# Two attention stages and the combine step of a mixture of experts: scores one unit ahead instead of two, a filler matmul, and expert rows scattered plain and weighted at the end

## The chip, the core and the metric

The kernel runs on one core of one Trainium2 chip. The metric is device time in microseconds (us) of one execution, lower is better. Two kernels are compared on the same chip by the ratio of their times.

## What is computed

The reference is a small two-block network over 512 latent tokens (and 256 context tokens in the first block) of width 1024, all in fp32. Cut to the parts that the change touches:

```python
def attend(q, k, v):                      # first block: 8 heads, 512 queries, 768 keys
    s = jnp.einsum('bqhd,bkhd->bhqk', q, k).astype(F32) * MLA_SCALE
    p = jax.nn.softmax(s, axis=-1).astype(v.dtype)
    return jnp.einsum('bhqk,bkhd->bqhd', p, v)
...
        scores = jnp.einsum('bqkgd,bskd->bkgqs', qblk, k).astype(jnp.float32) * scale
        p = jax.nn.softmax(scores, axis=-1).astype(v.dtype)   # second block: 8 heads of 64, 512 keys
...
    for e in range(N_EXPERTS):            # 16 experts, each token goes to 2 of them
        y_e = (jax.nn.silu(t @ w1[e]) * (t @ w3[e])) @ w2[e]
        out = out + combine[:, e:e + 1] * y_e
```

The block's output is x plus that sum, and it is the output of the kernel.

## The kernel before

Ten stages run one after the other, each a block of five instruction streams (TensorE, ScalarE, VectorE, GpSimd, SyncE) held together by semaphores; a barrier stands between stages. An fp32 matmul is done as three matmuls of rounded parts: ScalarE writes the high part, VectorE subtracts it to get the low part, and `three_passes` (L303 to L305) multiplies high by high, high by low and low by high. Three stages matter here.

**Two attention stages** share the function `attention`. The first has 768 keys ("MLA"), the second 512 ("GQA"; called with `SSD_HEADS`). The work is cut into 32 units u, one for each head and block of 128 queries. For each unit

- TensorE computes the scores into PSUM (L2283: 10 matmuls in MLA, 3 in GQA),
- VectorE finds the row peaks (`find_peak`: reduce L2360, scale L2361),
- ScalarE takes the exponential with its row sum (`raise_`, L2326, an ACTIVATE and a read of the accumulator),
- VectorE normalises (L2379 reciprocal, L2380 multiply; semaphore `normed`),
- TensorE transposes the probabilities (L2311, 6 or 4 transposes),
- ScalarE and VectorE split the result in high and low parts (`high` L2333, `low` L2366; semaphore `t_kept`),
- and TensorE multiplies by the values, half a pair of units at a time (`value`, 9 or 6 matmuls at L303 to L305); for every second unit ScalarE and VectorE split the output (L2338, L2372).

Each engine runs its list in order. `rooms.ahead` says how many units the scores and the peak search run ahead of the rest. Before, it is 2: in turn u TensorE does score(u+2), value, waits for `normed` of u, and transposes u; ScalarE does high(u-1), then raise(u+1); VectorE does normalise(u), low(u-1), (out_low), and find_peak(u+2).

**The experts stage** (`experts`) turns x into rows by token (`x_tok`), routes, and works off 23 tiles of 128 slots. In before, SyncE writes `x_tok` into the output at the start (L3362), and the share of each slot is computed on VectorE (`shares`, called after the second chunk), turned into slot order by 16 small matmul rows on TensorE in the first tile (L3497), and copied by VectorE (`slot_share`). For each tile GpSimd gathers token rows, TensorE runs the two projections over weights that stream in 1 MB chunks, ScalarE copies the result out scaled by the share (L3578), and GpSimd scatters the rows with addition onto the output in HBM (L3414). Each scatter waits for the one before. The last thing in the program is SyncE's wait for the last scatter (L3378).

## Time and profile before

| what | value |
|---|---|
| median of 3 runs (lowest, highest) | 3093.87 us (3091.11, 3112.75) |
| the profiled execution's own time | 3093.87 us |
| its span in the profile | 3092.1 us |
| TensorE matmul busy | 2848.7 us (92% of the span) |
| VectorE busy | 1723.5 us (56%) |
| ScalarE busy | 1214.7 us (39%) |
| GpSimd busy | 181.8 us (6%) |
| HBM read, written | 356.47 MB, 16.25 MB |

Times are from one profiled execution, in us from the start of its span, which is 1.8 us shorter than the execution's own time. MLA attention runs from about 1468 to 1595, GQA attention from about 2328 to 2416, and the experts stage from 2601 to the end. PE is TensorE (PEld its weight loads), DVE VectorE, ACT ScalarE, POOL GpSimd, SP SyncE. Busy time of PE is modelled and is no measure of how near it is to its peak.

### The profile page before, as it was taken

What the parts mean: (1) busy time and instruction counts of PE and PEld (TensorE: products, weight loads), DVE (VectorE), ACT (ScalarE), POOL (GpSimd) and SP (SyncE); (2) the same over time, 40 slices, a digit from 0 to 9 for tenths busy, and PEclk for the clock granted to TensorE, in tenths of its full rate; (3) what the DMA queues carried; (4) which work ended last, traced back from release to release, by engine and by line L of the source; (5) the groups of instructions that cost most, each with busy time, mean ns of one, the idle gap of its engine ahead of it and who ended that gap; (6) DMA issues with size and microseconds to landing.
All of it is one profiled execution on the core that took longest, in us unless ns stands there. A gap on an engine that the chain in (4) does not pass through costs nothing. (4 is left out here: it accounts for less than half of the span.)

```text
span 3092.1 us, 37662 instructions
## 1 busy us (share of the span) xinstructions
PE 2848.7 (92%) x14114; PEld 2310.5 (75%) x14114; DVE 1723.5 (56%) x2450; ACT 1214.7 (39%) x1621; POOL 181.8 (6%) x160
## 2 busy tenths in 40 slices
PE   7999989799999999897999999989978989899998
PEld 4854877688888888785877887867755677777776
DVE  3754643635667453526754433352258664788887
ACT  4210322324232242423434443243425422477776
POOL 0000001100011000000000000000000100122221
PEclk9999989899999999999999999989988998999999
DMA  6500320021345242112012221212200024799996
GB/s 248 163 26 6 123 96 2 28 95 69 116 142 177 68 158 96 59 34 58 1 48 89 95 95 68 95 62 82 88 15 1 1 68 164 268 363 359 356 351 221
DMA packets 79468, 359.71 MB, mean 116 GB/s; under 512 B 13554, under 2 KB 18451, under 8 KB 54772
## 3 DMA queue, kind: packets, MB, share of 16 engines
q1 hardware_dynamic: 61204, 307.74, 27.8%
q0 software_dynamic: 18144, 50.36, 5.3%
q8 instruction: 76, 1.25, 0.2%
q14 instruction: 44, 0.36, 0.0%
HBM read 356.47 MB, written 16.25 MB: 121 GB/s over the span
## 5 line engine op out<-in xcount | busy, mean ns | idle before, releaser
L303 PE MATMUL ps<-rounded,rounded 128*128 128x512 f32 (+1 forms) x3540 | 1301.3, 368 | 126.9 <-DVEq L1090 17.3
L304 PE MATMUL ps<-rounded,rounded 128*128 128x512 f32 (+1 forms) x3540 | 1282.1, 362 | 0.0
L305 PE MATMUL ps<-rounded,rounded 128*128 128x512 f32 (+1 forms) x3540 | 1280.0, 362 | 0.0
L303 PEld LDWEIGHTS ps<-rounded,rounded 128*128 128x128 f32 x3540 | 677.7, 191 | 266.1 <-issue 76.5
L305 PEld LDWEIGHTS ps<-rounded,rounded 128*128 128x128 f32 x3540 | 677.2, 191 | 102.7
L304 PEld LDWEIGHTS ps<-rounded,rounded 128*128 128x128 f32 x3540 | 678.0, 192 | 96.5
L282 DVE TENSOR_TENSOR rounded<-work,rounded 128x1024 fp32r<-128x1024 f32 (+3 forms) x224 | 306.1, 1369 | 743.8 <-ACT rounded L278 743.3
L278 ACT CAST rounded<-work 128x1024 fp32r<-128x1024 f32 (+3 forms) x224 | 260.5, 1165 | 708.5 <-PE ps L305 601.8
L3716 DVE TENSOR_TENSOR rounded<-work,rounded 128x2048 fp32r<-128x2048 f32 x138 | 309.8, 2285 | 70.9 <-ACT rounded L3536 70.9
L3536 ACT CAST rounded<-work 128x2048 fp32r<-128x2048 f32 x138 | 258.9, 1912 | 74.0 <-PE ps L305 74.0
L289 PE MATMUL ps<-cst 128*128 128x256 f32 x562 | 156.1, 439 | 36.3 <-PEq L169 36.3
L289 PEld LDWEIGHTS ps<-cst 128*128 128x128 f32 x562 | 122.8, 224 | 63.5 <-issue 43.5
L278 ACT ACT_TABLE_LOAD x34 | 43.6, 1283 | 192.9 <-PE ps L305 184.3
L493 DVE SCALAR_TENSOR_TENSOR work<-work,silu_c 128x256 f32<-128x256 f32 x224 | 103.6, 483 | 12.9 <-DMA work<-in_ada_w 7.1
L2283 PE MATMUL ps<-rounded,rounded 128*128 128x256 f32 (+2 forms) x416 | 96.7, 372 | 5.6 <-PEq L169 5.1
L1173 ACT ACTIVATE work<-work 128x768 f32<-128x768 f32 (+1 forms) x44 | 32.5, 739 | 126.5 <-DVE work L1208 126.5
L2333 ACT CAST rounded<-ps 128x768 fp32r<-128x768 f32 (+1 forms) x64 | 44.4, 694 | 94.1 <-PE ps L2311 94.1
L3414 POOL DMA_INDIRECT out_x<-h,whole x23 | 60.1, 2614 | 349.2 <-ACT h L3578 334.5
L1086 DVE SCALAR_TENSOR_TENSOR work<-ps,vec,work 128x255 f32<-128x255 f32 (+3 forms) x116 | 72.4, 653 | 13.9 <-ACT work L1056 9.9
L2283 PEld LDWEIGHTS ps<-rounded,rounded 128*128 128x128 f32 (+1 forms) x416 | 64.1, 193 | 19.6 <-issue 12.3
L1486 PE MATMUL ps<-work 128*128 128x512 f32 x160 | 71.2, 603 | 0.0
L918 DVE SCALAR_TENSOR_TENSOR work<-work,silu_c 128x512 f32<-128x512 f32 x98 | 67.7, 745 | 6.0 <-DMA work<-in_ada_w 4.2
(509 smaller groups left out, 2488.8 us busy)
## 6 DMA issues: line engine op xcount, KB each, us to landing
work<-in_moe SPq DMA_DIRECT2D x138, 1024.0 KB, 8.2
work<-in_ffn_up SPq DMA_DIRECT2D x44, 1024.0 KB, 4.8
work<-in_ada_w POOLq DMA_DIRECT2D x80, 512.0 KB, 4.1
work<-in_ffn_down SPq DMA_DIRECT2D x66, 512.0 KB, 3.4
work<-in_ada_w SPq DMA_DIRECT2D x4, 2048.0 KB, 25.4
work<-in_w_out SPq DMA_DIRECT2D x16, 512.0 KB, 3.5
work<-in_w_gates SPq DMA_DIRECT2D x16, 512.0 KB, 3.4
work<-in_w_in_hy SPq DMA_DIRECT2D x12, 512.0 KB, 4.5
```

Source lines behind the costliest of these rows:

```text
L278: self.k.nc.scalar.copy(self.parts[s][0], self.raw[s]).then_inc(self.rounded[s], 1)
L282: self.k.nc.vector.tensor_tensor(self.parts[s][1], self.raw[s], self.high_plain[s], ALU.subtract).then_inc(self.ready[s], 1)
L289: k.nc.tensor.matmul(k.bank(bank, 2 * P), k.const("ident"), k.cst[:, 0:2 * P], start=True, stop=True)
L303: k.nc.tensor.matmul(out, sh, mh, start=start, stop=False, **more)
L304: k.nc.tensor.matmul(out, sh, ml, start=False, stop=False, **more)
L305: return k.nc.tensor.matmul(out, sl, mh, start=False, stop=stop, **more)
L493: done = self.k.nc.vector.scalar_tensor_tensor(out=total, in0=tile, scalar=by, in1=total, op0=ALU.mult, op1=ALU.add)
L1086: nc.vector.scalar_tensor_tensor(out=out, in0=k.pair(p)[:, lo + o:hi + o], scalar=k.col(conv_w, n + tiles * (o + taps // 2)), in1=out, op0 ...
L1486: last = nc.tensor.matmul(bank(group, part), tab[part][:, a, n * P:(n + 1) * P], src[:, a, :], start=a == 0, stop=a == count - 1)
L2283: last = nc.tensor.matmul(scores(u)[:, t0 - lo:t0 - lo + n], queries, keys, start=i == 0, stop=i == len(products) - 1)
L3536: nc.scalar.copy(ring.parts[:, c % ring.SPLIT, 0, :], ring.raw[c % ring.RAW]).then_inc(ring.rounded, 1)
L3716: V.tensor_tensor(ring.parts[:, s, 1, :], ring.raw[c % ring.RAW], ring.plain[:, s, 0, :], ALU.subtract).then_inc(ring.ready, 1)
```

## The change

It has three parts.

1. `rooms.ahead` is 1 in both attention stages. ScalarE's list is written so that it stays as it was (it now raises u+ahead where it raised u+ahead-1). In turn u TensorE now does score(u+1) and VectorE find_peak(u+1).
2. In GQA a filler matmul (128x256, its result is not used) stands on TensorE ahead of each wait for `normed`.
3. In the experts stage the rows are no longer scaled when they are copied out. GpSimd scatters them plain into a new HBM tensor `y_rows` of 1024 rows (one for each token and choice), with no wait for the scatter before. The early store of `x_tok` and the 16 matmul rows for the shares go away. At the end SyncE waits for all scatters, loads `y_rows` back in 8 pieces of 512 KB, VectorE does x + share * y in 8 instructions, and SyncE stores the output in 4 pieces.

```diff
+        self.y_rows = nc.dram_tensor("y_rows", (2 * LAT, D), F32, kind="Internal").ap()
...
+        self.back_in = [ctx.enter_context(nc.semaphore(f"back_in{s}")) for s in range(8)]
...
                 if u >= 2:
                     value(u // 2 - 1, u % 2)
+                if rooms.idle_bank is not None:
+                    nc.tensor.matmul(rooms.idle_bank[:, 0:2 * P], k.const("ident"), k.cst[:, 0:2 * P], start=True, stop=True)
                 pe.wait_ge(normed, u + 1)
...
-            for u in range(ahead - 1):
+            for u in range(ahead):
                 raise_(u)
...
-                if u + ahead - 1 < n_units:
-                    raise_(u + ahead - 1)
+                if u + ahead < n_units:
+                    raise_(u + ahead)
...
-    rooms = AttentionRooms(probs, turned, [k.pair(0), k.pair(1)], [k.pair(2)], [k.bank(6), k.bank(7)], 2)
+    rooms = AttentionRooms(probs, turned, [k.pair(0), k.pair(1)], [k.pair(2)], [k.bank(6), k.bank(7)], 1)
...
-    rooms = AttentionRooms(probs, turned, [k.bank(b) for b in range(3)], [k.bank(4), k.bank(5)], [k.bank(6), k.bank(7)], 2)
+    rooms = AttentionRooms(probs, turned, [k.bank(b) for b in range(3)], [k.bank(4), k.bank(5)], [k.bank(6), k.bank(7)], 2, k.bank(3))
...
+    back = [k.plain(WORK_AT + j * 4 * D, 4, D) for j in range(2)]
...
-            for a in range(4):
-                for kept in tok_kept:
-                    sp.wait_ge(kept, a + 1)
-                sp.dma_start(out[a * P:(a + 1) * P, :], x_tok[:, a, :]).then_inc(delivered, 16)
...
             for b in range(2):
                 sp.wait_ge(scattered[b], 16 * ((EXPERT_TILES + 1 - b) // 2))
+            sp.wait_ge(ring.used, n_chunks)
+            for a in range(4):
+                for j in range(2):
+                    row = j * LAT + a * P
+                    sp.dma_start(back[j][:, a, :], k.y_rows[row:row + P, :]).then_inc(k.back_in[2 * a + j], 16)
+            for a in range(4):
+                sp.wait_ge(added, a + 1)
+                sp.dma_start(out[a * P:(a + 1) * P, :], x_tok[:, a, :]).then_inc(delivered, 16)
             sp.wait_ge(delivered, 64)
...
                 pool.wait_ge(y_kept, 2 * t + 2)
-                if t:
-                    pool.wait_ge(scattered[(t - 1) % 2], 16 * ((t + 1) // 2))
-                else:
-                    pool.wait_ge(delivered, 64)
-                pool.indirect_dma_start(out, bass.IndirectOffsetOnAxis(ap=row_of_slot[:, t:t + 1], axis=0), y[t % 2], None,
-                                        bounds_check=LAT - 1, oob_is_err=False, compute_op=ALU.add).then_inc(scattered[t % 2], 16)
+                pool.indirect_dma_start(k.y_rows, bass.IndirectOffsetOnAxis(ap=to_row[:, t:t + 1], axis=0), y[t % 2], None,
+                                        bounds_check=2 * LAT - 1, oob_is_err=False).then_inc(scattered[t % 2], 16)
...
-                        if t == 0 and pair == 0:
-                            pe.wait_ge(shared, 1)
-                            for c8 in range(8):
-                                last = nc.tensor.matmul(k.bank(4, EXPERT_TILES), at_pos[:, c8, :], at_tile[0][:, c8, :],
-                                                        start=c8 == 0, stop=c8 == 7)
-                            last.then_inc(share_listed, 1)
...
-                        nc.scalar.activation(y[(t - 1) % 2][:, half * 512:(half + 1) * 512], k.bank(4 + half), ACT.Copy,
-                                             scale=slot_share[:, t - 1:t]).then_inc(y_kept, 1)
+                        nc.scalar.copy(y[(t - 1) % 2][:, half * 512:(half + 1) * 512], k.bank(4 + half)).then_inc(y_kept, 1)
...
-            V.tensor_copy(row_of_slot, off).then_inc(indexed, 1)
+            link(V.tensor_copy(to_row, ids))
+            V.tensor_copy(from_row, off).then_inc(indexed, 1)
...
-            low(0, 2)
-            shares()
-            low(2, 1)
+            low(0, ring.SPLIT)
             for half in range(2):
                 seen_part(0, half)
-            low(3, 1)
...
+                if t == 3:
+                    shares()
...
+            for a in range(4):
+                for j, share in enumerate((p1, p2)):
+                    dve.wait_ge(k.back_in[2 * a + j], 16)
+                    put = V.scalar_tensor_tensor(out=x_tok[:, a, :], in0=back[j][:, a, :], scalar=share[:, a:a + 1],
+                                                 in1=x_tok[:, a, :], op0=ALU.mult, op1=ALU.add)
+                    if j == 0:
+                        link(put)
+                put.then_inc(added, 1)
```

What stands in a row at three places. First VectorE at the start of MLA attention (row is the room of the statistics, x that of the probabilities), before:

```order
L2353 UNCONDITIONAL_BRANCH
L2360 TENSOR_REDUCE row<-ps 128x1
L2361 TENSOR_SCALAR row<-row 128x1
L2360 TENSOR_REDUCE row<-ps 128x1
L2361 TENSOR_SCALAR row<-row 128x1
L2379 RECIPROCAL row<-row 128x1
L2380 TENSOR_SCALAR x<-x,row 128x3x256
L2360 TENSOR_REDUCE row<-ps 128x1
L2361 TENSOR_SCALAR row<-row 128x1
```

and in the changed kernel (its lines stand 4 higher here):

```order
L2357 UNCONDITIONAL_BRANCH
L2364 TENSOR_REDUCE row<-ps 128x1
L2365 TENSOR_SCALAR row<-row 128x1
L2383 RECIPROCAL row<-row 128x1
L2384 TENSOR_SCALAR x<-x,row 128x3x256
L2364 TENSOR_REDUCE row<-ps 128x1
L2365 TENSOR_SCALAR row<-row 128x1
L2383 RECIPROCAL row<-row 128x1
L2384 TENSOR_SCALAR x<-x,row 128x3x256
```

One peak search instead of two stands ahead of the first normalise. From there on the kinds of instructions follow each other as before, but each peak search belongs to the next unit and not to the one after it.

Second, TensorE at the start of GQA attention (the rounded rooms hold the parts of queries and keys, work the probabilities, cst the identity), before:

```order
L2283 MATMUL ps<-rounded_13312_11743,rounded_8192_11741 128x512
L2283 MATMUL ps<-rounded_14336_11744,rounded_8192_11741 128x512
L2283 MATMUL ps<-rounded_13312_11743,rounded_10240_11742 128x512
L2311 MATMUL ps<-cst,work 128x128 x4
L2283 MATMUL ps<-rounded_13312_11743,rounded_8192_11741 128x512
L2283 MATMUL ps<-rounded_14336_11744,rounded_8192_11741 128x512
```

and in the changed kernel:

```order
L2285 MATMUL ps<-rounded_13312_11743,rounded_8192_11741 128x512
L2285 MATMUL ps<-rounded_14336_11744,rounded_8192_11741 128x512
L2285 MATMUL ps<-rounded_13312_11743,rounded_10240_11742 128x512
L2310 MATMUL ps<-cst 128x256
L2315 MATMUL ps<-cst,work 128x128 x4
L2285 MATMUL ps<-rounded_13312_11743,rounded_8192_11741 128x512
```

The filler at L2310 stands between the last matmul of each turn and its transposes. It waits for nothing.

Third, SyncE at the end of the program, before:

```order
L3374 TENSOR_LOAD whole [waits odd_7]
L3374 ISA x2
L3375 ISA
L3375 DMA work<-in_moe 128x2048
L169 UNCONDITIONAL_BRANCH [waits odd_38,odd_50,odd_49]
```

and in the changed kernel:

```order
L3377 DMA work<-in_moe 128x2048
L3384 DMA work<-y_rows 128x1024 [waits odd_8,odd_48,odd_47]
L3384 DMA work<-y_rows 128x1024 x7
L3387 DMA out_x<-h 128x1024 [waits odd_37] x4
L171 UNCONDITIONAL_BRANCH [waits odd_38]
```

Eight loads and four stores now stand behind the wait for the scatters (odd_48 and odd_47) and for the last use of the weights (odd_8); each store waits for VectorE (odd_37).

## Rows read from the trace of the kernel before

**Rows 1.** Windows: stretch, its us, busy us (x instructions) of PE, PEld, DVE, ACT, POOL; clock, DMA, GB/s

```profile
1480.00:1580.00 100.00, 97.99 (x682) 87.50 (x681) 81.09 (x150) 49.76 (x96) 0.00 (x0) 1.00 0.00 1
2328.00:2340.00 12.00, 11.63 (x33) 7.98 (x33) 7.74 (x20) 5.37 (x11) 0.00 (x0) 0.50 0.00 1
2340.00:2408.00 68.00, 61.32 (x352) 44.74 (x351) 58.62 (x145) 38.83 (x94) 0.00 (x0) 1.00 0.00 1
2412.00:2424.00 12.00, 8.22 (x66) 7.17 (x65) 7.47 (x28) 6.47 (x16) 0.00 (x0) 1.00 0.00 0
2700.00:3000.00 300.00, 287.84 (x1345) 235.49 (x1344) 252.72 (x161) 226.02 (x193) 65.13 (x32) 1.00 0.98 358
```

**Rows 2.** Timeline of MLA attention, DVE and ACT: start, us, instruction, idle time before it

```profile
1540.77 0.75 DVE L2380 TENSOR_SCALAR x<-x,row 128x768 f32<-128x768 f32 x1
...
1544.18 0.15 DVE L2379 RECIPROCAL row<-row 128x1 f32<-128x1 f32 x1
1544.37 0.75 DVE L2380 TENSOR_SCALAR x<-x,row 128x768 f32<-128x768 f32 x1
...
1545.68 0.96 DVE L2366 TENSOR_TENSOR rounded<-ps,rounded 128x768 fp32r<-128x768 f32 x1 [0.56 <-ACT rounded L2333]
1545.81 0.92 ACT L2326 ACTIVATE x<-ps,row 128x768 f32<-128x768 f32 x1
...
1546.56 0.41 DVE L2372 TENSOR_TENSOR rounded<-ps,rounded 128x256 fp32r<-128x256 f32 x1
1546.61 0.21 ACT L2326 ACTIVATION_READ_ACCUMULATOR x<-ps,row 128x1 f32 x1
...
1546.89 0.94 DVE L2360 TENSOR_REDUCE row<-ps 128x1 f32<-128x768 f32 x1
...
1547.87 0.15 DVE L2361 TENSOR_SCALAR row<-row 128x1 f32<-128x1 f32 x1
...
1548.13 0.75 DVE L2380 TENSOR_SCALAR x<-x,row 128x768 f32<-128x768 f32 x1
```

**Rows 3.** Timeline of GQA attention, DVE and ACT

```profile
2357.67 0.49 DVE L2380 TENSOR_SCALAR work<-work,row 128x512 f32<-128x512 f32 x1
...
2358.34 0.69 DVE L2366 TENSOR_TENSOR rounded<-ps,rounded 128x512 fp32r<-128x512 f32 x1 [0.18 <-ACT rounded L2333]
...
2358.72 0.69 ACT L2326 ACTIVATE work<-ps,row 128x512 f32<-128x512 f32 x1
...
2359.06 0.43 DVE L2372 TENSOR_TENSOR rounded<-ps,rounded 64x256 fp32r<-64x256 f32 x1
...
2359.52 0.69 DVE L2360 TENSOR_REDUCE row<-ps 128x1 f32<-128x512 f32 x1
...
2360.24 0.15 DVE L2361 TENSOR_SCALAR row<-row 128x1 f32<-128x1 f32 x1
...
2362.74 0.49 DVE L2380 TENSOR_SCALAR work<-work,row 128x512 f32<-128x512 f32 x1
```

**Rows 4.** Timeline of the experts stage, PE: matmuls of the filler's kind and size

```profile
2623.76 3.70 PE L289 MATMUL ps<-cst 128*128 128x256 f32 x16
```

**Rows 5.** Experts stage: L3610 (ns min/median/max), DMA issues, SyncE's and GpSimd's lines

```profile
L3610 DVE SCALAR_TENSOR_TENSOR h<-h,work x4: 1277/1278/1286, 2622.3 to 2632.1; 128x1024 f32<-128x1024 f32 x4
...
work<-in_w_out SPq DMA_DIRECT2D x16, 512.0 KB, 3.5
...
2602.12 3.04 SPq L3358 DMA_DIRECT2D work<-in_moe  x6
...
L3362 SPq DMA_DIRECT2D out_x<-h x4: 379/416/434, 2605.3 to 2606.8; - x4
...
DMA to landing us min/median/max: 17.0/18.1/20.6
...
3086.47 1.55 POOL L3414 DMA_INDIRECT out_x<-h,whole  x1 [6.36 <-ACT h L3578]
```

**Rows 6.** Timeline of the first expert tile, PE

```profile
2652.39 1.86 PE L3497 MATMUL ps<-work 128*128 128x23 f32 x16
```

More of the change, by code:

```diff
@@ L2227, with __init__ @@
 class AttentionRooms:
-    def __init__(self, probs, turned, score_banks, turn_banks, out_banks, ahead):
-        self.probs, self.turned = probs, turned
+    def __init__(self, probs, turned, score_banks, turn_banks, out_banks, ahead, idle_bank=None):
+        self.probs, self.turned, self.idle_bank = probs, turned, idle_bank
         self.score_banks, self.turn_banks, self.out_banks, self.ahead = score_banks, turn_banks, out_banks, ahead
@@ L3658, in shares @@
                 link(V.tensor_tensor(p2, p1, gap, ALU.mult))
-                for j, share in enumerate((p1, p2)):
-                    mine = at_tile[0][:, 4 * j:4 * j + 4, :]
-                    last = V.tensor_tensor(mine, mine, share.unsqueeze(2).to_broadcast([P, 4, EXPERT_TILES]), ALU.mult)
-                last.then_inc(shared, 1)
             dve.wait_ge(summed, 1)
```

20 lines of the change are left out of this document (7 added, 13 removed).

## The prediction

> **What bounds the kernel now.** I read the windows first, then the timelines of the two attention stages with VectorE and ScalarE side by side, then the end of the experts stage. The windows [rows 1] show three different limits. In MLA attention TensorE is 98% busy and VectorE 81%: TensorE sets the pace. In GQA attention TensorE shows 61.3 us of 68 and VectorE 58.6: neither is full, the two pass work back and forth. In the experts stage TensorE is at 287.8 of 300 us while the DMA share is 0.98.
>
> The timelines say who waits for whom. In MLA two units (a pair) take 1548.13 - 1540.77 = 7.36 us [rows 2], and VectorE stands idle 0.56 us ahead of low (L2366), waiting for ScalarE's copy of a transposed block. Its peak search does not wait for anything, and the exponential at 1545.81 starts before the peak search of that turn (1546.89) has begun: it works on a peak found one turn earlier. That is what running two ahead buys. In GQA a pair takes 2362.74 - 2357.67 = 5.07 us [rows 3], with 0.18 us of waiting in front of L2366, and again the exponential (2358.72) starts ahead of the search (2359.52).
>
> **Part 1, ahead = 1.** ScalarE's list does not change: raise(u+1) in turn u. VectorE's list has the same kinds of instructions, but the search in turn u is now for u+1, the very unit whose exponential ScalarE wants next, and VectorE's next instruction, the reciprocal of u+1, needs that exponential. So VectorE and ScalarE close a loop with no slack in it: normalise(u), low(u-1), search(u+1), then raise(u+1) with VectorE idle, then normalise(u+1). VectorE has nothing to do in the meantime, as everything behind the reciprocal on its list waits too. The period of a unit becomes the length of this loop, unless TensorE is longer still.
>
> In MLA, start to start [rows 2]: reciprocal to multiply 1544.37 - 1544.18 = 0.19; multiply 0.75 less the 0.08 by which a next instruction starts early (L2366 has 0.96 but its follower comes after 0.88) = 0.67; low 0.88; reduce 1547.87 - 1546.89 = 0.98; scale 0.15; ScalarE's exponential and the read of its sum, 1546.61 + 0.21 - 1545.81 = 1.01; two handovers between engines at 0.04 each, the gap that the rows show between the reciprocal's end (1544.33) and the multiply = 0.08. Sum 3.96 us. Every second unit also has the output's low part, 1546.89 - 1546.56 = 0.33: 4.29 us. A pair: 8.25 us against 7.36, so +0.89, times 16 pairs = 14.2. If the overlaps of 0.08 do not hold in the new rhythm, the pair is some 0.3 longer and the sum 19; if a handover is partly hidden, 12. I take +15. TensorE's own work per pair is what fills 7.36 us now, so it fits under 8.25 with 0.9 us of new idle time.
>
> In GQA [rows 3]: 0.19 (from MLA, the same one-column operation); multiply 0.49 - 0.08 = 0.41; low 0.69 - 0.08 = 0.61; reduce 2360.24 - 2359.52 = 0.72; scale 0.15; exponential 0.69 + 0.09 for the read, as in MLA, = 0.78; handovers 0.08. Sum 2.94. Every second unit has low at 2359.06 - 2358.34 = 0.72 and the output part at 2359.52 - 2359.06 = 0.46 in place of 0.61: 3.51. A pair: 6.45 us against 5.07, +1.38, times 16 = 22. GQA loses more because before it did not have TensorE's long work to cover the same chain. Ends: if ScalarE's high(u-1), which now starts as the reciprocal does, is late for low, another 0.2 a unit, 28; if the loop overlaps better, 18. I take +22.
>
> **Part 2, the filler.** Sixteen matmuls of this kind take 3.70 us, 0.23 each [rows 4], at the full clock. TensorE's busy time in GQA is 0.90 of 5.07, or 4.6 us a pair [rows 1]; two fillers make it 5.0, under the loop's 6.45. It stands in front of a wait for `normed` that now comes late, so its 32 x 0.23 = 7 us are hidden: I price it at 0. If that cover were gone it would cost up to 7 us. It also keeps TensorE from lying idle in the gaps. At the start of the stage (2328 to 2340) the granted clock is 0.50, the 1.2 GHz level [rows 1], and there a filler costs twice as much and TensorE is the longer side; that is two or three units, at most 1.5 us, inside my rounding. After that the clock is 1.00, and the stretch behind the stage, where TensorE is busy 8.2 of 12 us, still shows 1.00 [rows 1]. The new GQA stage has 5.0 of 6.45, 78%, so I keep the full clock.
>
> **Part 3, experts.** In the steady tiles nothing on the path changes: TensorE and VectorE have the same lists, ScalarE's copy loses a scale, and GpSimd's scatter loses a wait that nobody else is behind. The scatter moves the same rows. Gain there: 0 (bound below under the rivals).
>
> At the opening 16 small matmuls go, 1.86 us on TensorE [rows 6]. The next tile then waits for VectorE's chunks, which do not come earlier, so between 0 and 1.9 us are gained. I take -1. The shares move to tile 3, five operations on four columns behind which VectorE has idle time in each tile.
>
> At the end all of it is new and exposed. Before, the program ends when the scatter issued at 3086.47 has landed [rows 5]. Now that landing only starts a sequence. SyncE issues 8 loads of 0.5 MB; a single transfer of this size takes 3.5 us to landing [rows 5]. VectorE then has 8 operations of the form of L3610, 1.28 us each [rows 5], 10.2 us, one behind the other as loads come in, and the last store adds 3.5: 3.5 + 10.2 + 3.5 = 17.2 if VectorE is the slower side. By bytes: 12 transfers make 6 MB. The nearest piece of the trace is the opening, six loads of 1 MB from 2602.12 and behind them four stores of 0.5 MB issued until 2606.8 that land 17.0 to 20.6 us after issue: 8 MB in 21.7 to 25.3 us [rows 5], so 16.3 to 19 us for 6 MB. Both ways agree; I take 17.5, with 15 and 21.5 as ends (loads and stores flowing faster than in the opening; or VectorE and the queue each held up by the other).
>
> The Trainium skill ("DMA: Bandwidth & Descriptors", section on the anatomy of one DMA) has a fixed cost of about 2 us and then the bytes at 436 GB/s. By that rule, 0.5 MB would take 3.2 us where the row has 3.5, the eight loads 11.6, and the tail, with one VectorE operation and one store behind them, 16.1 us instead of 17.5.
>
> **Sum.** 15 + 22 + 0 - 1 + 17.5 = 53.5 us on top of the profiled execution's 3093.87 us, which is also the median of the three runs: 3147 us, 1.7% slower. The ends add up to 12 + 18 - 1.9 + 15 = 43 and 19 + 28 + 21.5 = 68.5, so 3137 to 3162 for this case alone. A measurement of this kernel can tell about 1% (31 us) from no change.
>
> **Rivals.** *The attention loop does not close* (the other side: not slower). If VectorE's idle time ahead of L2366 and the exponential's place already stand for most of this chain, TensorE goes on setting 7.36 and 5.07 us a pair and the stages cost nothing more; only the tail is left, 3093.9 + 17.5 - 1 = 3110 us, within 1%. For it: TensorE is 98% busy in MLA. Against: the loop is made of durations in the rows, has no second path, and is 0.9 and 1.4 us longer than the present pairs. The point from which it decides is a loop shorter than 7.36 and 5.07 us a pair. I give it 6%.
>
> *GQA stays at 1.2 GHz.* With more idle time TensorE might not reach, or might lose, the upper level. Then, by the first 12 us of the stage (33 matmuls, 11.6 us busy, 0.35 us each) and 352 matmuls in 68 us, 13 a unit, a unit takes 13 x 0.35 + 0.46 for the filler = 5.0 us, a pair 10.0 instead of 5.07: +79 in place of +22, about 3204 us. For it: the clock is at 0.50 when the stage begins [rows 1], and at this level TensorE would be the bound. Against: just that makes it busy without gaps, which is how it rose before, and the filler is there. 4%. The Trainium skill ("TensorE: Matmul & The Clock Gate", section on what's actually happening) says that the throttled state is the default and that activity releases it. By that rule the stage rises to the full clock as before, which the windows bear out.
>
> *The experts stage gets faster.* The additions in HBM and the waits between scatters go while DMA is at a share of 0.98. If TensorE's 12.2 us of 300 without work came from there [rows 1], the stage of some 440 us would win up to 18 us: 3147 - 18 = 3129 us. For it: the share of 0.98. Against: weights have a ring of six chunks, and a busy DMA is what a ring that refills at once looks like. 7%.
>
> **Chances and range.** 83% for the forecast, 6% for no cost in attention (3110), 4% for the low clock (3204), 7% for a faster experts stage (3129). The range must hold 8 in 10: the forecast's own 3137 to 3162, opened a little on both sides for the unknown handovers, 3131 to 3163. Faster by over 1%: only if two gains come together, 1%. Within 1%: the first rival and a little of the third, 7%. Slower by over 1%: 92%.
>
> **What would show it.** In the changed profile VectorE waits for ScalarE's exponential ahead of every reciprocal, about 1 us, and no longer ahead of L2366's successor; pairs take 8.25 and 6.45 us; MLA attention is 15 us longer, GQA 22. The fillers show as 32 matmuls of 256 columns inside TensorE's gaps, and the clock in GQA is 1.00 after the first 12 us. A tile of the experts stage keeps its period. Behind the last scatter stand 8 loads, 8 VectorE operations of about 1.28 us and 4 stores, 17.5 us to the last landing. The prediction is wrong if pairs stay near 7.36 and 5.07, if the clock in GQA stays at 0.50, or if the tail is under 15 or over 21.5 us.

## The result: 3152.6 us, 1.7% slower, and the profile after

The changed kernel takes 3152.6 us (median of 4 runs, 3150.84 to 3155.25), the kernel before 3096.11 (4 runs, 3091.11 to 3112.75). The ratio is 1.0166, 95% interval 1.0144 to 1.0187. The profiled execution took 3147.75 us with a span of 3145.3, 53.2 us more than the span of before. Its lines stand a little lower in the file: in the attention L2364 is the peak search, L2383 the reciprocal, L2384 the multiply, L2370 low, L2330 the raise, L2337 high, L2285 the scores, L2310 the filler, L2315 the transposes, and L305 to L307 the three passes.

Cut at the same events in both traces, the 53.2 us are:

| stretch | before | after | difference |
|---|---|---|---|
| MLA, first to last multiply | 110.2 | 125.3 | +15.1 |
| from there to GQA's first multiply | 748.2 | 743.0 | -5.2 |
| GQA, first to last multiply | 78.1 | 105.1 | +27.0 |
| from there to the router's load | 191.3 | 195.9 | +4.6 |
| router's load to the first scatter | 85.4 | 81.4 | -4.0 |
| first to last scatter | 399.6 | 399.8 | +0.2 |
| last scatter to the end | 5.6 | 21.6 | +16.0 |

The rest, -0.4, lies ahead of MLA's first multiply. Two cuts fall inside a stage. From MLA's last multiply to the first load behind the stage it takes 11.6 us before and 9.5 after, so 2.1 of the 5.2 us given back are MLA's own end, and the MLA stage as a whole is 12.9 us longer (121.9 to 134.8 from its first multiply to that load). From GQA's last multiply to its last VectorE instruction it takes 5.7 us before and 8.2 after, so 2.4 of the 4.6 us are GQA's, and the GQA stage is 29.4 us longer.

Windows of the kernel after: the stretch, its us, busy us of PE, PEld, DVE, ACT, POOL, then TensorE's granted clock, the DMA share and GB/s. They answer to [rows 1].

```profile
1480.00:1580.00 100.00, 87.37 (x606) 77.87 (x605) 72.90 (x136) 44.41 (x85) 0.00 (x0) 1.00 0.00 1
2340.00:2352.00 12.00, 11.44 (x33) 7.50 (x32) 6.80 (x19) 4.06 (x10) 0.00 (x0) 0.50 0.00 1
2356.00:2440.00 84.00, 66.36 (x368) 48.65 (x368) 54.60 (x136) 35.34 (x88) 0.00 (x0) 1.00 0.00 1
2740.00:3040.00 300.00, 287.87 (x1345) 235.36 (x1344) 253.41 (x166) 223.02 (x193) 68.31 (x32) 1.00 0.96 359
```

In MLA TensorE has gone from 98% to 87% busy with VectorE at 73%: no engine is full, as in a loop in which the engines wait for each other. The experts' steady stretch is the same to 0.03 us of TensorE's work.

The timeline of VectorE in MLA after answers to [rows 2] (start, us, instruction, in brackets the idle time before it and what ended it):

```profile
1541.12 0.17 DVE L2383 RECIPROCAL row<-row 128x1 f32<-128x1 f32 x1 [1.06 <-ACT x L2330]
1541.32 0.75 DVE L2384 TENSOR_SCALAR x<-x,row 128x768 f32<-128x768 f32 x1
1541.98 0.94 DVE L2370 TENSOR_TENSOR rounded<-ps,rounded 128x768 fp32r<-128x768 f32 x1
1542.84 0.95 DVE L2364 TENSOR_REDUCE row<-ps 128x1 f32<-128x768 f32 x1
1543.83 0.15 DVE L2365 TENSOR_SCALAR row<-row 128x1 f32<-128x1 f32 x1
1545.04 0.16 DVE L2383 RECIPROCAL row<-row 128x1 f32<-128x1 f32 x1 [1.06 <-ACT x L2330]
...
1549.29 0.17 DVE L2383 RECIPROCAL row<-row 128x1 f32<-128x1 f32 x1 [1.06 <-ACT x L2330]
```

VectorE waits for one thing only, ScalarE's raise, 1.06 us ahead of each reciprocal, and for nothing ahead of low. Units take 3.92 and 4.25 us, a pair 8.17 against 7.36.

GQA looks different. The timelines of VectorE, ScalarE and TensorE over one unit of the kernel after (ScalarE up to the next raise), beside [rows 3]:

```profile
2400.04 0.15 DVE L2383 RECIPROCAL row<-row 128x1 f32<-128x1 f32 x1
2400.23 0.49 DVE L2384 TENSOR_SCALAR work<-work,row 128x512 f32<-128x512 f32 x1
2402.04 0.69 DVE L2370 TENSOR_TENSOR rounded<-ps,rounded 128x512 fp32r<-128x512 f32 x1 [1.32 <-ACT rounded L2337]
```

```profile
2400.75 0.69 ACT L2330 ACTIVATE work<-ps,row 128x512 f32<-128x512 f32 x1 [2.33 <-PE ps L2315]
...
2401.43 0.58 ACT L2337 CAST rounded<-ps 128x512 fp32r<-128x512 f32 x1
...
2403.55 0.69 ACT L2330 ACTIVATE work<-ps,row 128x512 f32<-128x512 f32 x1 [1.54 <-DVE row L2365]
```

```profile
2398.81 0.38 PE L305 MATMUL ps<-rounded,rounded 128*128 128x256 f32 x1 [1.37 <-DVE rounded L2370]
...
2399.62 0.59 PE L2310 MATMUL ps<-cst 128*128 128x256 f32 x2
2400.05 0.60 PE L2315 MATMUL ps<-cst,work 128*128 128x128 f32 x4
```

Here the reciprocal waits for nothing. The waits are ahead of low (VectorE for ScalarE's high), ahead of the raise (ScalarE for TensorE's transposes) and ahead of value (TensorE for low). The raise of the unit that follows waits for something else: VectorE's peak search (1.54 us), which stands behind low in VectorE's list. So the ring that sets the time goes round once in a pair of units. Start to start, from the transposes at 2400.05 to those at 2406.83, it is transposes 0.70, raise 0.68, high 0.61, low 0.61, peak search 0.71 + 0.19, raise 0.67, high 0.61, low 0.75, value 0.82 and filler 0.43, together 6.78 us. A pair takes 6.77 us at full clock. A filler shows as two rows and takes 0.43 from start to start (2399.62 to 2400.05), and it is in this ring once, not twice.

**A correction to what stands ahead of the prediction.** The section on the change says that `rooms.ahead` is 1 in both attentions and that ScalarE's list stays as it was. That holds for MLA alone. The diff shows GQA with ahead 2 and `k.bank(3)` as idle bank. As the raise was rewritten from u+ahead-1 to u+ahead, ScalarE in GQA now raises two units ahead. With two tiles for the probabilities, raise(u+2) must wait until TensorE has transposed unit u, and high(u) stands behind it in ScalarE's list. That is the wait of 2.33 us above, in every second unit.

The end of the kernel after, timeline of all engines, beside [rows 5]:

```profile
3123.68 0.97 POOL L3420 DMA_INDIRECT y_rows<-h,whole  x1 [6.90 <-ACT h L3574]
3125.77 4.26 SPq L3384 DMA_DIRECT2D work<-y_rows  x8
3129.35 1.28 DVE L3752 SCALAR_TENSOR_TENSOR h<-work,h 128x1024 f32<-128x1024 f32 x1 [12.83 <-DMA work<-y_rows]
...
3132.10 9.53 SPq L3387 DMA_DIRECT2D out_x<-h  x4
3132.34 5.17 DVE L3752 SCALAR_TENSOR_TENSOR h<-work,h 128x1024 f32<-128x1024 f32 x4 [0.27 <-DMA work<-y_rows]
3138.40 1.28 DVE L3752 SCALAR_TENSOR_TENSOR h<-work,h 128x1024 f32<-128x1024 f32 x1 [0.89 <-DMA work<-y_rows]
3139.99 1.28 DVE L3752 SCALAR_TENSOR_TENSOR h<-work,h 128x1024 f32<-128x1024 f32 x1 [0.30 <-DMA work<-y_rows]
```

The first load has landed 3.6 us after the first issue, and VectorE's eight operations of 1.28 us follow the landings one by one.

How soon the last scatter lands, before (windows 3086 to 3093) and after (3123 to 3146), with its median us from issue to landing:

```profile
out_x<-h,whole POOLq DMA_INDIRECT x1, 2.7
```

```profile
y_rows<-h,whole POOLq DMA_INDIRECT x1, 2.1
```

The 16.0 us of the table are a difference of two ends, and no duration. Before, the last scatter lands at 3089.2 and the span ends 2.9 us later. After, it lands at 3125.8, the last store (issued at 3141.3, 3.6 us to landing) lands at 3144.9, and the span ends 0.4 us later. So the added sequence itself takes 19.1 us from landing to landing. It costs 16.0 because the plain scatter landed 0.6 us sooner and 2.5 us less stands behind the last landing.

### The profile page after: what moved, and what is told of

Same layout as the page of the kernel before. It is cut to its first block and busy times, and to the rows that moved or that the text cites. A ratio compares the mean times of both kernels' runs of the same rounds, so it can differ in the third digit from the quotient of the medians.

```text
span 3145.3 us, 37748 instructions
## 1 busy us (share of the span) xinstructions
PE 2857.3 (91%) x14162; PEld 2313.7 (74%) x14162; DVE 1732.4 (55%) x2456; ACT 1208.9 (38%) x1621; POOL 184.2 (6%) x160
## 5 line engine op out<-in xcount | busy, mean ns | idle before, releaser
L305 PE MATMUL ps<-rounded,rounded 128*128 128x512 f32 (+1 forms) x3540 | 1300.9, 367 | 153.0 <-DVE rounded L2370 38.3
L307 PE MATMUL ps<-rounded,rounded 128*128 128x512 f32 (+1 forms) x3540 | 1279.1, 361 | 0.0
L305 PEld LDWEIGHTS ps<-rounded,rounded 128*128 128x128 f32 x3540 | 676.6, 191 | 294.0 <-issue 80.1
L307 PEld LDWEIGHTS ps<-rounded,rounded 128*128 128x128 f32 x3540 | 675.9, 191 | 103.0
L291 PE MATMUL ps<-cst 128*128 128x256 f32 x562 | 149.2, 424 | 35.9 <-PEq L171 35.9
L2285 PE MATMUL ps<-rounded,rounded 128*128 128x256 f32 (+2 forms) x416 | 97.2, 373 | 5.1 <-PEq L171 5.1
L1088 DVE SCALAR_TENSOR_TENSOR work<-ps,vec,work 128x255 f32<-128x255 f32 (+3 forms) x116 | 72.4, 653 | 14.5 <-ACT work L1058 10.6
L2285 PEld LDWEIGHTS ps<-rounded,rounded 128*128 128x128 f32 (+1 forms) x416 | 64.4, 194 | 18.7 <-issue 12.4
L2370 DVE TENSOR_TENSOR rounded<-ps,rounded 128x768 fp32r<-128x768 f32 (+1 forms) x64 | 52.3, 817 | 42.3 <-ACT rounded L2337 42.3
L3420 POOL DMA_INDIRECT y_rows<-h,whole x23 | 51.5, 2241 | 344.0 <-ACT h L3574 344.0
```

The lines of the kernel that those rows point to most:

```text
L291: k.nc.tensor.matmul(k.bank(bank, 2 * P), k.const("ident"), k.cst[:, 0:2 * P], start=True, stop=True)
L305: k.nc.tensor.matmul(out, sh, mh, start=start, stop=False, **more)
L307: return k.nc.tensor.matmul(out, sl, mh, start=False, stop=stop, **more)
L1088: nc.vector.scalar_tensor_tensor(out=out, in0=k.pair(p)[:, lo + o:hi + o], scalar=k.col(conv_w, n + tiles * (o + taps // 2)), in1=out, op0 ...
L2285: last = nc.tensor.matmul(scores(u)[:, t0 - lo:t0 - lo + n], queries, keys, start=i == 0, stop=i == len(products) - 1)
```

## Experiments

Times are medians, and the ratio is that of the kernel to before, measured beside it. "Pair at full clock" is the time over two units between multiplies (L2380 in before) where the granted clock is 1.00.

### One part of the change at a time

**mla_one**: MLA's part alone.

```diff
-    rooms = AttentionRooms(..., [k.pair(2)], [k.bank(6), k.bank(7)], 2)
+    rooms = AttentionRooms(..., [k.pair(2)], [k.bank(6), k.bank(7)], 1)
```

ScalarE's list stays as in before here: the run has the raise distance as a number of its own, 1.

> The kernel before with the first attention's ahead at 1 and nothing else changed. Theory 1 (the stages add up: what the trace of after shows between its stage markers is what each part costs alone): the MLA stage is 12.4 us longer, with a pair of units at 8.17 us against 7.36, all other stages as before; span 3092.1 + 12 = 3104. Theory 2 (my prediction's price of the closed loop, 8.25 a pair): +15, span 3107. Theory 3 (the stage's loss is partly one of the clock, given or taken by what the other edits did before and behind it): anything else, with the pair of units still at 8.17 and the difference in stages that this kernel does not touch.

Measured: 3120.8 us against 3100.78, ratio 1.0045 (1.0023 to 1.0068). First to last multiply 125.3 us, a pair 8.17: the same as in the whole change. Its runs spread from 3100.98 to 3125.65, and the profiled one (3121.36) lost time in GQA, whose code is untouched. Units there took 4.0 us instead of 2.5 until 2388. These are the windows of its GQA stage:

```profile
2350.00:2360.00 10.00, 10.00 (x33) 7.04 (x31) 5.03 (x12) 3.98 (x10) 0.00 (x0) 0.50 0.00 1
...
2380.00:2390.00 10.00, 10.00 (x39) 7.42 (x39) 6.40 (x17) 3.73 (x10) 0.00 (x0) 0.60 0.00 0
2390.00:2400.00 10.00, 8.97 (x53) 6.54 (x52) 8.60 (x22) 5.67 (x15) 0.00 (x0) 1.00 0.01 2
```

Before, in its profiled execution, reached 1.00 at about 2340. So MLA's part costs 15.1 us between its multiplies and 12.9 us as a stage, the same 134.8 us against 121.9 as in the whole change. That is theory 1; the times alone, with their spread, can't tell it from theory 2. Theory 3 holds too: another stage's clock differs from run to run.

**gqa_both, gqa_lead2, gqa_filler**: GQA's part, and its two halves (`lead` is how far ahead the raise runs, 1 in before).

```diff
-            for u in range(ahead - 1):
+            for u in range(rooms.lead):
...
-                if u + ahead - 1 < n_units:
-                    raise_(u + ahead - 1)
+                if u + rooms.lead < n_units:
+                    raise_(u + rooms.lead)
...
+                if rooms.idle_bank is not None:
+                    nc.tensor.matmul(rooms.idle_bank[:, 0:2 * P], k.const("ident"), k.cst[:, 0:2 * P], start=True, stop=True)
...
-    rooms = AttentionRooms(..., [k.bank(4), k.bank(5)], [k.bank(6), k.bank(7)], 2)
+    rooms = AttentionRooms(..., [k.bank(4), k.bank(5)], [k.bank(6), k.bank(7)], 2, 2, k.bank(3))
```

The last line is that of gqa_both. gqa_lead2 ends in `2, 2` (no filler) and gqa_filler in `2, 1, k.bank(3)`.

> The kernel before with the second attention as in after: ScalarE raises two units ahead, and TensorE has one 256-column filler in each unit. Theory 1 (stages add up): the GQA stage goes from 88.45 to about 118 us, a pair of units from 5.07 to 6.77; span 3092 + 29.5 = 3121.5. Theory 3 (the start of the stage is dearer in after for another reason than its own edits, since the clock stood at .50 for 26 us of the stage at 2328 to 2354 against 11.5 us in before): pair 6.77 as well, but the stage 5 to 7 us shorter than 118, span 3115.

> The kernel before with ScalarE raising two units ahead in the second attention, without the filler. Theory R (the cost sits in the order on ScalarE: raise(u+2) waits for the transposes of unit u and stands ahead of high(u), so that each unit runs transposes, raise .78, high .58, low .69, value in a row): most of the 29.5 us is here; a unit loses the filler's .44 alone, so the pair falls from 6.77 to about 5.9 or 6.3 us, +15 to +21 us, span 3107 to 3113. Theory F (the filler on TensorE is what costs, the order on ScalarE only shifts waits): pair near 5.07, span within 3 us of 3092.

> The kernel before with the filler in the second attention and ScalarE raising one unit ahead as before. On record I priced the filler at nothing, hidden in TensorE's wait. Its two rows took .44 us from start to start in the trace of after, and stand between value and transposes. Theory F: the loop of a unit passes through TensorE's row of value, filler, transposes, so each unit grows by up to .44 us: 32 x .44 = 14 us, pair 5.07 to 5.95, span 3106. Theory R (hidden, as on record): pair 5.07 to 5.2, span 3092 to 3096. If the two theories both hold for their own edit, this kernel's loss and that of the kernel with two units ahead alone add up to the 29.5 us of both; if they share a wait, the sum of the two is more than 29.5.

| kernel | median us | ratio to before (95%) | pair at full clock |
|---|---|---|---|
| before | 3100.78 | | 5.07 |
| gqa_filler | 3109.76 | 1.0029 (1.0016 to 1.0042) | 5.91 |
| gqa_lead2 | 3135.88 | 1.0098 (1.0076 to 1.0119) | 6.34, in few units |
| gqa_both | 3126.89 | 1.0076 (1.0055 to 1.0098) | 6.77 |

The filler alone is not hidden: 0.42 us a unit, as theory F said. At full clock the raise two ahead alone adds 1.27 us to a pair, the filler alone 0.84, and both together 1.70, less than the sum of 2.11: with the raise two ahead the filler adds 0.43 to a pair, as in the ring above. gqa_both's pair of 6.77 is theory 1's. Its stage is 5.2 us longer than the one of after between multiplies (110.3 against 105.1) and not shorter, so its theory 3 is out; its clock rose 30 us behind the first peak search, in after 15 us behind it.

In time the raise two ahead alone is the dearest of the three, dearer than together with the filler, which none of my theories had. The windows of its GQA stage say why:

```profile
2330.00:2386.00 56.00, 51.12 (x158) 36.35 (x159) 29.81 (x77) 19.44 (x47) 0.00 (x0) 0.50 0.00 0
2392.00:2408.00 16.00, 12.70 (x65) 9.49 (x65) 10.85 (x28) 6.30 (x15) 0.00 (x0) 0.89 0.00 1
2414.00:2455.00 41.00, 37.12 (x121) 26.70 (x119) 19.97 (x50) 14.04 (x35) 0.00 (x0) 0.52 0.00 0
```

The clock rises near 2388, dips to 0.50 near 2400 and falls back near 2412, after a stretch in which TensorE worked 12.70 of 16 us. Most units run at 4.3 us. With the filler the same order rises at 2355 in its profile and stays up:

```profile
2325.00:2350.00 25.00, 23.89 (x69) 15.96 (x68) 11.56 (x32) 8.08 (x20) 0.00 (x0) 0.50 0.00 1
2356.00:2436.00 80.00, 63.42 (x355) 46.59 (x353) 51.80 (x131) 33.63 (x84) 0.00 (x0) 1.00 0.00 1
```

So the filler costs time in a good rhythm and gives some back in a bad one. That it is the filler which holds the clock is what the pair of kernels suggests; one profile of each does not prove it, though all 5 runs of gqa_lead2 show a mean clock of 0.947 to 0.952 and the 4 of gqa_both 0.960 to 0.961.

**gqa_as_forecast**: the change as I had misread it.

```diff
-    ..., [k.bank(4), k.bank(5)], [k.bank(6), k.bank(7)], 2)
+    ..., [k.bank(4), k.bank(5)], [k.bank(6), k.bank(7)], 1, 1, k.bank(3))
```

> The kernel before with the second attention as I had read the change when I predicted: scores one unit ahead (before: two), raises one ahead as before, one filler in each unit. On record I gave a pair of units of this 6.45 us, 1.38 more than before, by a loop closed between VectorE and ScalarE, and nothing for the filler. Theory A (my loop): pairs at 6.4 to 6.5 once the clock is full. Theory B (the filler costs its .43 in each unit here too, as it did alone, where pairs went from 5.07 to 5.92): pairs at 6.45 + .86 = 7.3. Theory C (TensorE runs everything in a row, so that one unit ahead costs nothing beside the filler): 5.9. The rise of the clock in the stage comes at a moment that differs from kernel to kernel, 1.5 us dearer for each unit before it, so the pair at full clock is what decides, not the total.

Measured: 3116.66 us against 3099.65, ratio 1.0059 (1.0040 to 1.0078). At full clock units of 2.92, 3.51, 2.91 and 3.24 us follow each other, 6.29 a pair, where I had 6.45. Its VectorE timeline has the loop that I described:

```profile
2390.09 0.15 DVE L2363 TENSOR_SCALAR row<-row 128x1 f32<-128x1 f32 x1
2391.09 0.16 DVE L2381 RECIPROCAL row<-row 128x1 f32<-128x1 f32 x1 [0.85 <-ACT work L2328]
```

Theory A: the loop was priced right, and in it the filler is hidden, for a kernel that is not the one in the diff.

**gqa_three_probs**: GQA as in after, with a third tile for the probabilities.

```diff
-             for b in range(2)]
+             for b in range(3)]
```

> The second attention as in after (raises two units ahead, filler), with three tiles for the probabilities instead of two, all else as in before: raise(u+2) then waits for the transposes of unit u-1 instead of unit u. Theory R (the .84 us that a unit costs at full clock is ScalarE standing in raise(u+2) until TensorE has turned unit u, with high(u) behind it): that wait goes, and a pair of units falls from 6.77 to what the filler alone cost, 5.9. Rival (the cost is the place of high(u) behind raise(u+2) in ScalarE's order, whatever that raise waits for): raise(u+2) then runs early, high(u) still comes after it, and the pair stays above 6.4.

Measured: 3113.49 us against 3097.9, ratio 1.0046 (1.0029 to 1.0063). A pair takes 6.11 us. ScalarE no longer waits for the transposes:

```profile
2397.28 0.69 ACT L2328 ACTIVATE work<-ps,row 128x512 f32<-128x512 f32 x1 [1.54 <-DVE row L2363]
...
2397.96 0.58 ACT L2335 CAST rounded<-ps 128x512 fp32r<-128x512 f32 x1
```

The result lies between the two theories (5.9, and above 6.4). Of the 0.86 us that a pair costs beyond the kernel with the filler alone (6.77 less 5.91) 0.66 was that wait. The other 0.20 is the rival's share: high(u) still stands behind raise(u+2), which now waits in every unit for the peak search of the same turn, as it did in every second unit of after.

**experts**: the experts' part alone, both attentions as in before. Its core:

```diff
-                if t:
-                    pool.wait_ge(scattered[(t - 1) % 2], 16 * ((t + 1) // 2))
-                else:
-                    pool.wait_ge(delivered, 64)
...
+            for a in range(4):
+                for j in range(2):
+                    row = j * LAT + a * P
+                    sp.dma_start(back[j][:, a, :], k.y_rows[row:row + P, :]).then_inc(k.back_in[2 * a + j], 16)
```

> The kernel before with the expert stage of after alone. Theory 1 (stages add up): opening 4 us shorter, tail 16.0 longer, the rest of the stage and both attentions as before: from the router's load to the end 490.6 + 12.1 = 502.7 us, span 3104. Theory 2 (my prediction's terms, -1 and +17.5): 507. If the 4 us of the opening came from a clock that happened to stay up in the profiled run of after, and not from the edit, the first scatter comes 83 to 85 us after the router's load instead of 81.4.

Measured: 3115.77 us against 3099.65, ratio 1.0042 (1.0023 to 1.0062). Router's load to first scatter 82.0 us, steady 399.8, tail 22.7: 504.5 us to the end, between theory 1 (502.7) and theory 2 (507). The opening is below the 83 to 85 us of the third reading, so its gain goes with the edit. Ratios of the three parts add up: 0.45 + 0.76 + 0.42 = 1.63% against 1.66% for the whole, each known to about 0.2.

**half_adds**: the experts' part without four of the eight multiply-adds; the output lacks the second expert's share.

```diff
+                for j in range(2):
+                    dve.wait_ge(k.back_in[2 * a + j], 16)
+                V.scalar_tensor_tensor(out=x_tok[:, a, :], in0=back[0][:, a, :], scalar=p1[:, a:a + 1],
+                                       in1=x_tok[:, a, :], op0=ALU.mult, op1=ALU.add).then_inc(added, 1)
```

> The expert stage of after alone, with the four of VectorE's eight multiply-adds at the end left out that add the second choice's rows, so the output lacks the second expert's share; all eight loads and four stores stay. Theory D (the tail is set by the bytes that the eight loads and four stores move): the time from the last scatter to the end stays at 21.6 to 22.7 us, less 1.3 at the most. Theory V (VectorE's eight rows of 1.28 us, with their waits, set it): 5.1 us less, 17.

Measured: 3111.69 us against 3097.9; the tail is 21.3 us (3084.80 to 3106.1). The end of its timeline:

```profile
3084.80 0.97 POOL L3420 DMA_INDIRECT y_rows<-h,whole  x1 [6.93 <-ACT h L3574]
3086.90 5.07 SPq L3384 DMA_DIRECT2D work<-y_rows  x8
...
3095.14 1.28 DVE L3752 SCALAR_TENSOR_TENSOR h<-work,h 128x1024 f32<-128x1024 f32 x1 [1.99 <-DMA work<-y_rows]
3097.68 1.29 DVE L3752 SCALAR_TENSOR_TENSOR h<-work,h 128x1024 f32<-128x1024 f32 x1 [1.26 <-DMA work<-y_rows]
3100.78 1.28 DVE L3752 SCALAR_TENSOR_TENSOR h<-work,h 128x1024 f32<-128x1024 f32 x1 [1.81 <-DMA work<-y_rows]
```

Half of VectorE's work goes (5.1 us), its waits behind the first operation grow from 1.8 to 5.1 us, and the end comes 1.4 us sooner than in experts (22.7 us). Theory D: the transfers set most of the tail, and VectorE's operations hide behind them but for about 1.4 us (the tails of experts and after, with equal code, differ by 1.1).

### Orders of the loop, and the clock

**mla_peak_first**: MLA as in after, with VectorE's peak search ahead of low.

```diff
+                if ahead == 1 and u + 1 < n_units:
+                    find_peak(u + 1)
                 if u:
                     low(u - 1)
...
-                if u + ahead < n_units:
+                if ahead > 1 and u + ahead < n_units:
                     find_peak(u + ahead)
```

> The first attention with one unit ahead as in after, but VectorE finds the peak of unit u+1 before it makes the low part of unit u-1, not behind it; all else as in before. On record: the loop of a unit is reciprocal, multiply, low, peak on VectorE, then 1.06 us in which VectorE waits for ScalarE's raise. Theory V (that loop sets the unit): low, .94 us, goes into the wait of 1.06, and the pair falls from 8.17 to 7.3 to 7.6, where TensorE's own row of some 7.3 a pair takes over. Rival (the unit is set by TensorE, which waits .99 us for low before its value): low comes later, TensorE waits longer, pair 8.2 or more.

Measured: 3157.09 us against 3097.9, ratio 1.0195 (1.0150 to 1.0240). Pairs of 10.6 us: the rival, and worse than it. The timelines of VectorE and TensorE:

```profile
1527.88 0.96 DVE L2362 TENSOR_REDUCE row<-ps 128x1 f32<-128x768 f32 x1 [1.64 <-PE ps L2283]
...
1528.94 0.95 DVE L2368 TENSOR_TENSOR rounded<-ps,rounded 128x768 fp32r<-128x768 f32 x1
```

```profile
1525.24 0.85 PE L2313 MATMUL ps<-cst,x 128*128 128x128 f32 x6 [1.12 <-DVE rounded L2368]
1525.84 2.00 PE L2283 MATMUL ps<-rounded,rounded 128*128 128x256 f32 x10
```

Transposes, the scores of the next unit but one, peak, low, and again transposes now stand in one ring: MLA has one tile for transposed blocks, so unit u is transposed only when low(u-1) is done, and low(u-1) had been put behind a search that needs scores from behind the transposes of u-1. My loop was right for the order that it was read from; I had not checked who waits for what I moved.

**turn_first**: before, with the transposes ahead of value on TensorE in both attentions. Nothing of the change is in it.

```diff
-                if u >= 2:
-                    value(u // 2 - 1, u % 2)
                 pe.wait_ge(normed, u + 1)
...
                 last.then_inc(t_done, 1)
+                if u >= 2:
+                    value(u // 2 - 1, u % 2)
```

> The kernel before with TensorE's order in a unit changed from score, value, transposes to score, transposes, value; nothing of the change under study is in it. Theory R (the loop that sets a unit goes from VectorE's multiply by TensorE's transposes, ScalarE's high copy and VectorE's low to the next value, with value in a row with them): taking value out from between multiply and transposes shortens a pair of units by .3 us in the first attention (7.36 to 7.05) and by .4 in the second (5.07 to 4.65), span 3080 against 3092. Rival (the engines' busy time in a pair is the limit, not the order): TensorE is busy in a pair of the first attention for nearly all of it, so no change there, and at most .1 in the second; span within 3 us of before.

Measured: 3080.01 us against 3099.65, ratio 0.9928 (0.9902 to 0.9954), better than both kernels. Pairs take 6.96 and 4.41 us instead of 7.36 and 5.07, which is theory R and a little more; the rival's limit of 3 us is out. TensorE has no gaps left in either stage:

```profile
1480.00:1570.00 90.00, 89.79 (x645) 82.73 (x644) 76.35 (x142) 48.62 (x91) 0.00 (x0) 1.00 0.00 1
2340.00:2390.00 50.00, 49.96 (x297) 37.37 (x297) 48.07 (x124) 34.25 (x80) 0.00 (x0) 1.00 0.00 1
```

**warm**: before, with 16 more of the filler's matmuls in the stage ahead of GQA.

```diff
+            keep_running(k, 4, 7)
             pe.wait_ge(inverted, 1)
...
                 if n >= 4:
+                    keep_running(k, 3, 0)
                     pe.wait_ge(normed, n - 3)
...
+            keep_running(k, 6, 0)
```

> The kernel before with 16 more matmuls of the filler's kind (4, 3, 3 and 6) on TensorE in the stage ahead of the second attention, where TensorE waits for VectorE and its granted clock falls to .50 (2317 in the trace of before). They compute nothing. Theory K (what differs between executions in the second attention is when the clock rises again: 2339.5 in the profile of before, 2386 in that of the kernel with the first attention's edit alone, at 1.5 us a unit): with the clock kept up into the stage, the first units take 2.5 us instead of 4.0, the span falls by 5 to 10 us below the typical before, and the spread of the runs (3092 to 3109 for before in the last comparison) narrows. Rival (the clock's fall is not to be had back by fillers, or the fillers push out the end of the stage that they stand in): no change or up to 4 us slower, and the same spread.

Measured: 3107.91 us against 3099.65, ratio 1.0007 (0.9991 to 1.0023), and the spread is no smaller (3097.36 to 3123.89). Windows of the profiled run (its GQA stage begins near 2333):

```profile
2330.00:2340.00 10.00, 8.59 (x33) 5.90 (x31) 5.66 (x16) 4.77 (x10) 0.00 (x0) 0.84 0.01 2
2340.00:2350.00 10.00, 9.40 (x32) 6.70 (x31) 6.15 (x15) 3.50 (x9) 0.00 (x0) 0.50 0.00 0
...
2390.00:2400.00 10.00, 10.00 (x36) 7.51 (x35) 5.35 (x15) 3.23 (x8) 0.00 (x0) 0.50 0.00 0
2400.00:2410.00 10.00, 8.97 (x50) 6.45 (x50) 8.32 (x21) 5.56 (x14) 0.00 (x0) 0.95 0.00 1
```

The clock was up when GQA began (units of 2.06 and 1.97 us), fell within three units, and came back only at 2400. It had also fallen ahead of the stage, from 2325 to 2332, with the added matmuls in place. So these fillers held the clock neither ahead of the stage nor in it: the rival.

**turn_first_shares**: turn_first, with the share work of before moved later.

```diff
-                        if t == 0 and pair == 0:
+                        if t == 0 and pair == 1:
                             pe.wait_ge(shared, 1)
...
-            low(0, 2)
-            shares()
-            low(2, 1)
+            low(0, ring.SPLIT)
             for half in range(2):
                 seen_part(0, half)
-            low(3, 1)
+            shares()
```

> A candidate to beat both kernels: before, with TensorE's transposes ahead of value in both attentions (3080.0 us median against 3099.7 when alone), and with the expert stage's share work later, on VectorE behind the second part of the first tile instead of behind the second chunk, on TensorE behind the second pair of the first tile's up products instead of the first. Theory O (the opening's gain in after, 85.4 to 81.4 and 82.0 us from the router's load to the first scatter, is the share work off the way of the first tile): part of it is had here too, since VectorE's 1.4 us of it no longer stand ahead of the low parts; 83 to 84.5 us, and 3078. Rival (the gain was the clock's alone, which in the kernel with the first attention's edit alone gave 88.5 us for the same code): 85 to 89, no gain over 3080.

Measured: 3079.26 us against 3097.9, ratio 0.9932 (0.9911 to 0.9953): no different from turn_first. Router's load to first scatter was 91.8 us, longer, not shorter. Theory O is out. The rival's "no gain" held, but 91.8 lies above its 85 to 89.

## Why the prediction held, and where it did not

I predicted 3147 us, 53.5 above the profiled execution; the profiled execution after came to 3147.75, and the median to 3152.6, inside the range. The sum is better than its steps, and that is luck. By stage the profiled 53.2 us are MLA +12.9 (forecast 15), GQA with its filler +29.4 (22 + 0), opening -4.0 (-1), steady tiles +0.2 (0), tail +16.0 (17.5), and -1.3 in stages that the change leaves alone. GQA's miss of 7.4 us is made up by the others, which together came out 7.7 us lower.

*MLA, +15.* Right in mechanism, and in size but for the end of the stage, which came 2.1 us sooner behind the last multiply. The pair is 8.17 where I had worked out 8.25, the wait ahead of each reciprocal 1.06 where I had "about 1 us", and first to last multiply grew by 15.1. The stretch behind it gave back 5.2, of which 2.1 are that end. For the rest, from MLA's last multiply to GQA's first peak search it takes anything from 740.5 to 746.1 us in the kernels that leave it as it is (745.9 in before, 740.7 in after), so I put it down to no part of the change.

*GQA, +22.* The step that failed: "ScalarE's list does not change". I applied MLA's edit to GQA. The forecast loop between VectorE and ScalarE does not exist there (the reciprocal waits for nothing). The ring of after runs over all three engines, twice through raise, high and low and once through peak search, value, filler and transposes, 6.77 us a pair where I had 6.45. Two runs bear on it: gqa_three_probs takes 0.66 us a pair away by adding a tile, and gqa_as_forecast shows that the loop which I priced at 6.45 takes 6.29 in the kernel that has it. The stage cost 27.0 us between its first and last multiply and 29.4 with its end. Of the 27.0, 23 are 27 units at 0.85, the rest the first four units, mostly at 1.2 GHz. The prices of two different loops happened to lie near each other.

*Filler, 0.* Wrong: the 16 rows of [rows 4] are 8 matmuls, so each takes 0.43 to 0.46 us and not 0.23, and alone it costs that in each unit (gqa_filler). In after it is in the ring between value and transposes once a pair, 0.43 us (6.34 in gqa_lead2, 6.77 with it), some 7 us over the stage. It is hidden only in the loop that I had forecast (gqa_as_forecast).

*Low clock in GQA.* I had this as a rival for the whole stage, at 4%. It happens in parts: the rise came at about 2340 in before, at 2355 in gqa_both, near 2388 in mla_one, with 1.5 us lost a unit. In gqa_lead2 and warm it also fell again inside the stage. The rule of the Trainium skill ("TensorE: Matmul & The Clock Gate", section on what's actually happening), that activity releases the throttle, fits before. It does not fit mla_one as it stands, where TensorE was busy in 10.00 of 10 us from 2350 on and the clock was still 0.50 at 2380; there the measurement decides.

*Experts, opening -1.* Too small: 4.0 here. In the profiles of the ten kernels that have the share matmuls in the first tile where before has them this stretch takes 85.4 to 90.0 us, in the three without them 81.4 to 82.0. Windows of the last 40 to 50 us of it, after and then mla_one:

```profile
2682.00:2724.00 42.00, 35.36 (x168) 28.10 (x167) 27.87 (x20) 24.41 (x22) 4.87 (x4) 1.00 0.77 294
```

```profile
2665.00:2714.00 49.00, 41.19 (x192) 33.51 (x191) 29.43 (x23) 24.43 (x22) 3.87 (x4) 0.93 0.69 253
```

So 4 to 8 us, of which the matmuls themselves are 1.9. Over the last 42 us the clock is at 1.00 in all three without them and at 0.92 to 0.96 in the others. Why it dips there was not tried. The three kernels also lack the early store of x_tok and VectorE's share work ahead of the first tile, and no run takes these out one by one; turn_first_shares, which keeps the store and only moves the share work, gained nothing (91.8 us). So what gives the rest of the 4 us stays open.

*Experts, steady 0.* Right: 399.6 to 399.9 us in all fourteen profiles, scatter with addition or plain.

*Tail, +17.5.* The 16.0 us measured are the difference of the two ends. The sequence that I priced, from the landing of the last scatter to the last landing, took 19.1 us. My sum by bytes had 16.3 to 19 us, my sum by VectorE's operations 17.2, and half_adds shows that the bytes were the right way. That the difference came out at 16.0 is in part the 3.1 us that went from behind the last scatter, which I had not thought of. The page "DMA: Bandwidth & Descriptors" of the Trainium skill, in its section on the anatomy of one DMA, gives its rule of 2 us and then the bytes at 436 GB/s for transfers that GpSimd issues; the estimate of 16.1 us from it, for loads that SyncE issues, is 3.0 below the 19.1. While the transfers ran (3127 to 3144) the trace shows 365 GB/s on average, under the 436 of the page.

## What to carry to other kernels

Read each call site of an edited constant: one number moved a different loop in each attention, and a distance written as u+ahead means another thing when one of its two users is rewritten. The period of a unit, or of a pair, was in these loops that of the longest ring through all engines, so before moving an instruction, follow both what it waits for and who is queued behind it: the best and the worst kernel here (turn_first, mla_peak_first) differ from their neighbours by a single step moved past another. And the accumulation that was added at the end of this program put nearly its whole transfer time on the path, while its arithmetic was mostly hidden.

## What was not expected of the hardware

How long TensorE's granted clock stays at 1.2 GHz in GQA differs widely between kernels with the same GQA code: from the first peak search to the rise it is some 10 us in before, 48 in mla_one and 66 in warm (there the clock was up for the first 6), with units of 4.0 us instead of 2.5 meanwhile. TensorE shows 10.00 of 10 us busy in most of those windows and still the clock stays down. Within one kernel, mean clock and time go together (mla_one: 3101 to 3109 us at 0.961 to 0.962, 3113 to 3126 at 0.953 to 0.958), and this spread is as large as the price of one part of the change. What sets the moment off stays open.
